# Seven-product groups: two panels one after the other instead of an interleaved order

## What was changed

The order of the products in a group is replaced. Before, four panel pairs were worked in two lists, in which the products of the second pair are mixed among those of the first. After, each pair runs all seven products, in the order s1, s5, s6, s3, s7, s2, s4, and then the next pair does. The product's operands, the chains, the banks and the places of the other engines' steps (counted in units from the start of the group) stay as they are.

```diff
 CHAIN_START = ("s1", "s2", "s5")
-PAIR_ORDER = ([("s1", 0), ("s5", 0), ("s1", 1), ("s2", 0), ("s6", 0), ("s3", 0), ("s7", 0), ("s5", 1), ("s4", 0),
-               ("s6", 1), ("s2", 1), ("s7", 1), ("s3", 1), ("s4", 1)],
-              [("s1", 0), ("s5", 0), ("s6", 0), ("s2", 0), ("s7", 0), ("s3", 0), ("s1", 1), ("s4", 0), ("s5", 1),
-               ("s6", 1), ("s2", 1), ("s7", 1), ("s3", 1), ("s4", 1)])
+ONE_PAIR = ("s1", "s5", "s6", "s3", "s7", "s2", "s4")
+PAIR_ORDER = [[(kind, p) for p in range(2) for kind in ONE_PAIR]] * 2
```

## What the kernel has to compute

```
hn = rmsnorm(x, p['norm_ffn_pre'][l])
f = jnp.square(jax.nn.relu(hn @ p['mlp_up'][l])) @ p['mlp_down'][l]     # (1056,1024)@(1024,4096) @ (4096,1024)
x = x + rmsnorm(f, p['norm_ffn_post'][l])
```

## Where the time went without the edit

| | before |
|---|---|
| median of three runs | 2110.86 us |
| profiled execution: its own time / span | 2110.42 / 2108.3 us |
| granted TensorE clock, mean | 0.999 |
| PE busy | 2098.7 us (100%) |
| VectorE busy | 1241.4 us (59%) |
| ScalarE busy | 731.9 us (35%) |
| GpSimd busy | 308.9 us (15%) |
| products (evacuations at L1740) | 322, 704 ns each |

### One profiled run, no edit

One profiled execution on the slowest core, in us unless ns is written; L12 is line 12 of the kernel. 1 busy time (PEld: TensorE's weight loads), 2 busy tenths in 40 slices (PEclk: granted clock), 3 DMA queues, 4 the chain that ended last, 5 costly groups with the idle time before them and its releaser, 6 DMA issues.

```text
span 2108.3 us, 34020 instructions
## 1 busy us (share of the span) xinstructions
PE 2098.7 (100%) x14048; PEld 2087.4 (99%) x14048; DVE 1241.4 (59%) x1876; ACT 731.9 (35%) x1253; POOL 308.9 (15%) x335
## 2 busy tenths in 40 slices
PE   9999999999999999999999999999999999999998
PEld 9999999999999999999999999999999999999998
DVE  8766368364755747545953332384566475664737
ACT  6673345132232322424511112352323233132334
POOL 2000000031221312200033332000113021131200
PEclk9999999999999999999999999999999999999999
DMA  4111422111111111114311114131111111111124
GB/s 165 39 35 40 141 78 85 51 44 48 51 51 51 51 51 51 41 41 143 123 51 41 51 42 142 41 123 51 41 51 51 51 51 50 51 42 50 51 74 151
DMA packets 209417, 138.81 MB, mean 66 GB/s; under 512 B 6993, under 2 KB 205777, under 8 KB 209265
## 3 DMA queue, kind: packets, MB, share of 16 engines
q1 hardware_dynamic: 208544, 135.51, 21.0%
q10 hardware_dynamic: 720, 1.13, 0.1%
HBM read 119.22 MB, written 17.40 MB: 65 GB/s over the span
## 4 chain that ended last, share of the span: by engine, by line
PE 99%; DVE 1%; issue 0%; DMA 0%; ACT 0%; DVEq 0%; ACTq 0%
PE ps L958 25%; PE ps L959 25%; PE ps L960 25%; PE ps L1004 7%; PE ps L1006 7%; PE ps L1007 7%; PE ps L1080 1%; PE ps L1108 0%; PE ps L1034 0%; PE ps L1025 0%; DMA w_all_raw<-in_w_in_even_dram 0%; PE ps L1021 0%; PE ps L1091 0%; DVE w_all_raw L1642 0%; PE ps L1067 0%
## 5 line engine op out<-in xcount | busy, mean ns | idle before, releaser
L958 PE MATMUL ps<-x_hi,w_all 128*128 128x352 f32 x2304 | 751.1, 326 | 0.0
L960 PE MATMUL ps<-x_hi,w_all 128*128 128x352 f32 x2304 | 739.3, 321 | 0.0
L959 PE MATMUL ps<-x_lo,w_all 128*128 128x352 f32 x2304 | 739.1, 321 | 0.0
L959 PEld LDWEIGHTS ps<-x_lo,w_all 128*128 128x128 f32 x2304 | 433.3, 188 | 2.2
L958 PEld LDWEIGHTS ps<-x_hi,w_all 128*128 128x128 f32 x2304 | 432.3, 188 | 2.7
L960 PEld LDWEIGHTS ps<-x_hi,w_all 128*128 128x128 f32 x2304 | 432.2, 188 | 0.0
L1004 PE MATMUL ps<-h_hi,w_all 128*128 128x264 f32 x1288 | 366.6, 285 | 0.1
L1006 PE MATMUL ps<-h_lo,w_all 128*128 128x264 f32 x1288 | 366.2, 284 | 0.0
L1193 ACT CAST w_all<-w_all_raw 128x1024 fp32r<-128x1024 f32 (+1 forms) x166 | 203.8, 1228 | 467.3 <-DMA w_all_raw<-in_mlp_up_dram 191.5
L1007 PE MATMUL ps<-h_hi,w_all 128*128 128x264 f32 x1288 | 365.5, 284 | 0.0
L1740 DVE TENSOR_TENSOR f<-ps,f 128x528 f32<-128x528 f32 x322 | 224.7, 704 | 121.4 <-PE ps L1007 121.3
(11 more groups left out here) (234 smaller groups left out, 2519.6 us busy)
## 6 DMA issues: line engine op xcount, KB each, us to landing
w_all_raw<-in_mlp_up_dram SPq DMA_DIRECT2D x60, 512.0 KB, 3.9
w_all_raw<-in_mlp_down_dram SPq DMA_DIRECT2D x114, 256.0 KB, 3.0
x_save<-f SPq DMA_DIRECT2D x9, 1408.0 KB, 6.1
x_old<-x_save SPq DMA_DIRECT2D x9, 1408.0 KB, 11.8
w_all_raw<-in_c_w_in_dram SPq DMA_DIRECT2D x22, 512.0 KB, 3.6
w_all_raw<-in_w_in_even_dram SPq DMA_DIRECT2D x12, 512.0 KB, 3.5
x_old<-in_x_cols_dram SPq DMA_DIRECT2D x3, 1408.0 KB, 12.4
w_all_raw<-in_w_out_even_dram SPq DMA_DIRECT2D x6, 512.0 KB, 4.0
```

What stands on the lines that cost most here:

```text
L958: nc.tensor.matmul(dst, wh, hi, start=(i == 0), stop=False)
L959: nc.tensor.matmul(dst, wh, lo, start=False, stop=False)
L960: last = nc.tensor.matmul(dst, wl, hi, start=False, stop=(i == len(order) - 1))
```

## On the chip

The edit cost 2.0% of the run time.

| | before | after |
|---|---|---|
| median (four runs each, same chip) | 2110.96 us (2110.13 to 2111.16) | 2152.95 us (2151.39 to 2153.43) |
| profiled execution: own time / span | 2110.42 / 2108.3 us | 2151.39 / 2149.3 us |
| granted TensorE clock, mean | 0.999 | 0.995 |
| PE busy | 2098.7 us (100%) | 2110.7 us (98%) |
| VectorE busy | 1241.4 us | 1239.6 us |

The ratio is 1.0199, with a 95% interval of 1.0187 to 1.021: the change costs 42 us. The instructions are the same 34020 ones, and those of VectorE take as long as before.

The account below looks back on a forecast made before the run. The prediction took TensorE to bound the kernel wherever the change acts. Per group it added 2.4 us for T2, 0.5 for T3 and 0.2 for collisions: 12 x 3.1 = 37 us, 2110.9 + 37 = 2148 us, between 2138 and 2160 us.

Parts of the forecast that it names:

- main step: At each group's start, TensorE stands still in s6, now third product, until T2's low half is made: about 2.4 us.
- TensorE sets the end, so a wait of it is paid in full: Whole kernel: the chain that ended last is 99% TensorE, so its waits count fully and idle time elsewhere repays nothing.
- s6 waits for T2, about 2.4 us in each group, all twelve alike: Third product: T2's low half ends at 630.45 us, the second product at 628.27; 2.2 us, 2.4 with restart, twelve times.
- The 0.2 us of it for the restart: Part of the s6 wait: TensorE's restart after standing still, raising the estimate from 2.2 to 2.4 us.
- s7 then waits for T3's low half, 0.5 us in each group: T3's low half follows s6's evacuation and s7 is two products after s6: 0.2 to 0.8 us, taken as 0.5.
- 0.2 us in each group for weight sums and low halves that collide more: Allowance in each group for weight sums and low halves colliding more in the new order: 0.2 us.
- Each chain keeps one product between two of its own, and that is enough: Chains in the new order: one product still lies between two of a chain, which sufficed before; no separate cost given.
- the way to the other side: Matmuls 3% faster over 470 us of products return 14 us, T2 wait half hidden: near 2111 us; 1% chance of faster.
- two terms of the forecast's own sum, two terms that were too large: In each group, s7's wait for T3's low half, 0.5 us, and the collisions of weight sums and low halves, 0.2 us.

## Afterwards

### Why the prediction was right in its main step, and what it left out

The prediction was 2148 us, between 2138 and 2160 us; 2152.95 us was measured. The main cause of the 42 us is this: the new order makes s6 the third product of a group, where it was the fifth, but VectorE still makes the low half of its operand T2 only behind the evacuation of the second product and behind GpSimd's T4 subtraction (for which it idles 0.33 us in the group looked at; no run moved one of the two). TensorE, which nothing held up before, stands still for it in each of twelve groups, 28.0 us in all by the trace. With the old order put back in the first list of each group alone the kernel took 2111.04 us; with it put back in the second list alone it took 2151.54 us.

- *TensorE sets the end, so a wait of it is paid in full.* Right as far as it goes: the span grew by 41.0 us, while the busy times of VectorE, ScalarE and GpSimd stayed within 3 us of before. Five of the twelve groups paid more than their waits, as the last point says.
- *s6 waits for T2, about 2.4 us in each group, all twelve alike.* Right in mechanism and nearly in size: 2.48 us lost from start to start and 0.08 us in the step behind it, 2.56 us. Twelve of those are 30.7 us, where 28.8 us were forecast. The 0.2 us of it for the restart came from no row; the trace shows 0.10 us from the end of T2's low half to the first matmul, and the 0.08 us. The twelve waits are alike (2.3 us each by the trace, one 2.5), but what follows them is not. With s6 made to read T1, which is ready earlier, the kernel took 2128.62 us.
- *s7 then waits for T3's low half, 0.5 us in each group.* The wait is there, but only in the seven groups whose clock stayed up: 0.41 us in six of them and 0.24 us in the one with a single pair, 2.7 us in all, where 6 us were forecast. The range given for it, 0.2 to 0.8 us, does not come out of its own figures: 0.7 + 0.71 - 1.46 and 0.7 + 1.29 - 1.46 are -0.05 and 0.53 us.
- *0.2 us in each group for weight sums and low halves that collide more.* Wrong. No product waited for such a collision: with only the second list of each group in the new order no wait of a product appears and the time is that of before, and in the kernel as changed the waits for T2 and T3 make up the whole cost of a group at full clock, 2.56 + 0.41 against 2.98 us. These 2.4 us did not come.
- *Each chain keeps one product between two of its own, and that is enough.* Right for the kernel as changed: with only the second list in the new order no product waits. At a group's start it holds only because s6 is late anyway: with T2 out of the way s6 waited for the evacuation of s1 instead, 0.72 us in the group looked at.
- *Matmuls might run faster and pay it back* (the way to the other side). They did not: at full clock starts are 0.12 us apart, before and after. The 2111 us given for this way leave out two terms of the forecast's own sum; 2148 - 14 - 14.4 is about 2120 us.
- *What was missing: the price of the standstill after it ends.* The sum took a wait at its own length. In five of twelve groups of the profiled execution the granted clock then fell from 1.00 to 0.50 for about 3.3 us, which cost 1.5 us and spared the wait for T3, 1.1 us net. With the wait filled by 16 matmuls that add nothing to the result, s6 began as late as before, the clock stayed at 1.00, and the kernel took 2145.99 us, 7.0 us less by the medians and 5.0 us by the spans of the profiled executions. Without this term the sum of the waits, 12 x 2.98 = 35.8 us, would have ended near 2147 us. That the forecast of 2148 us ended within 5 us of the measured time is in part luck: two terms that were too large, by 3.3 and 2.4 us, stood in for a part of the missing one.

### What to carry to other kernels

An order of work on one engine is tied to the programs of the others: when an item moves forward in a list, ask what makes its operand, behind which of that engine's other steps it stands, and at what time of the trace it was finished; the difference to the new start is the wait. Look at the start of each group first, since there the operands are still being made; further on the same order can be free, as it was here for the second list of each group. And where TensorE is the engine that sets the end, a wait of it may cost more than it lasts: read the granted clock in the microseconds behind it.

### What the runs showed of the hardware that was not expected

A standstill of TensorE of 2.6 us between two starts, in a stream whose granted clock had been 1.00 for 177 us or longer, was followed in some groups by about 3.3 us at a granted clock of 0.50. This came in five of twelve groups in one execution of the changed kernel, 0.5 to 1.1 us after the matmuls had resumed, and in six of twelve, 0.3 to 1.5 us after, in an execution of the kernel with only the first list in the new order. In neither was a group hit that followed directly on a hit one. The length of the standstill does not decide it alone: the longest of all, 3.17 us from start to start in the second of these executions, was not followed by a fall. Shorter ones, when s6 was made to read T1 (0.72 us idle in the group looked at, 1.3 us at the longest), never were. When the 2.6 us were filled with 16 matmuls that add nothing to the result, the clock stayed at 1.00 in all twelve groups.

The Trainium skill (TensorE: Matmul & The Clock Gate, What's actually happening) says that the clock gate follows how busy the engine has lately been, with levels of 1.2 and 2.4 GHz. The granted clocks of 0.50 and 1.00 agree with these levels, and the filled wait agrees with activity as the cause. Why some groups are hit and others with the same standstill are not, no run here tells.

The times of the changed kernel also spread over 2.0 us, from 2151.39 to 2153.43 us, where those of before spread over 1.0 us. A varying number of such stretches would do that: the two longer executions have a mean granted clock of 0.994 and the two shorter ones of 0.995. That was not tested further.
